# One more expert's rows summed in memory, and the sum read back in the last down phase

### What is the reference?

```python
def swiglu(x, wg, wu, wd):
    h = jax.nn.silu(jnp.einsum('bld,df->blf', x, wg)) * jnp.einsum('bld,df->blf', x, wu)
    return jnp.einsum('blf,fd->bld', h, wd)

def moe(x, w_router, wg, wu, wd):
    ...
    y = jnp.zeros(x.shape, jnp.float32)
    for e in range(N_EXPERTS):                      # 8 experts, top 2 of them per token
        y = y + gates[..., e:e + 1] * swiglu(x, wg[e], wu[e], wd[e]).astype(jnp.float32)
    return y.astype(x.dtype)

# in layer(): h = h + moe(hn, ...); then
gate = jax.nn.sigmoid(jnp.einsum('bld,de->ble', h, w_ple_gate[i]).astype(jnp.float32))
e = jnp.einsum('blp,pd->bld', p_l, w_ple[i]).astype(jnp.float32)
h = h + (gate * e).astype(h.dtype)
```

### What does the change do?

`BY_DMA` goes from 6 to 7: the seventh expert's rows are added in memory too. GpSimd reads the sum back after the seventh add; the transposes of the summed rows and the additions to `h` stand in d7, after its units 8, 9 and 10. The seventh expert's scatter in d7, its selection matrix and its residual rows are gone. One more pair of row numbers (`to_row`) is made.

```diff
-BY_DMA = NE - 2
+BY_DMA = NE - 1
...
-SUM_AFTER = {11: (0, 1), 12: (2, 3), 13: (4, 5), 14: (6, 7)}
-LAST_SCATTER_AFTER = {3: (0, 1), 5: (2, 3), 7: (4, 5), 9: (6, 7)}
+SUM_AFTER = {8: (0, 1), 9: (2, 3), 10: (4, 5, 6, 7)}
...
@@ TensorE, down
-                elif i == 0 and e < NE - 1:
-                    pe.wait_ge(h_added, DC)
...
@@ TensorE, experts
-                            if e == BY_DMA + 1 and i in SUM_AFTER:
-                                for m in SUM_AFTER[i]:
-                                    summed_columns(m)
                         else:
                             down(e, i)
...
-                            if e == NE - 1 and i in LAST_SCATTER_AFTER:
-                                for m in LAST_SCATTER_AFTER[i]:
-                                    scatter(NE - 2, m)
+                            if e == NE - 1 and i in SUM_AFTER:
+                                for m in SUM_AFTER[i]:
+                                    summed_columns(m)
...
@@ VectorE, slot_values
-                if p < BY_DMA // 2:
+                if p < (BY_DMA + 1) // 2:
...
@@ VectorE, y_out_lo
                 if e < BY_DMA:
                     return
-                if e == NE - 1:
-                    dve.wait_ge(sc_full, 2 * DC)
...
@@ VectorE, experts
-                            if e == BY_DMA + 1 and i in SUM_AFTER:
-                                for m in SUM_AFTER[i]:
-                                    scattered(BY_DMA - 1, m)
...
-                            if e == NE - 1 and i in LAST_SCATTER_AFTER:
-                                for m in LAST_SCATTER_AFTER[i]:
-                                    scattered(NE - 2, m)
+                            if e == NE - 1 and i in SUM_AFTER:
+                                for m in SUM_AFTER[i]:
+                                    scattered(BY_DMA - 1, m)
...
@@ GpSimd, add_rows
-                pool.wait_ge(rows_ready, (1, 3, 5)[e // 2])
+                pool.wait_ge(rows_ready, (1, 3, 5, 7)[e // 2])
...
@@ GpSimd, experts
                     for e in (2 * p - 2, 2 * p - 1):
                         add_rows(e)
+                add_rows(BY_DMA - 1)
                 pool.wait_ge(sum_added, 16 * BY_DMA)
```

### Where does the old version spend its time?

How to read it: one execution, slowest core, us unless ns; L and a number is a source line. 1 busy time by engine, 2 the same in 40 slices (tenths; PEclk the granted TensorE clock), 3 DMA queues, 4 the chain that set the end, 5 groups by cost and what they waited for, 6 DMA issues and landing times.

```text
span 931.6 us, 14292 instructions
## 1 busy us (share of the span) xinstructions
PE 896.3 (96%) x5873; PEld 778.6 (84%) x5873; DVE 703.8 (76%) x791; ACT 523.0 (56%) x585; POOL 201.2 (22%) x196
## 2 busy tenths in 40 slices
PE   6979999999999998989999999999999999999995
PEld 6979899999999998989887777777777777777795
DVE  6767485655565586767468998889898889898976
ACT  5312464443445355321446868777787878786763
POOL 5559131100110012568240410000100010010011
PEclk9989899999999999989899999999999999999998
DMA  9995357746675553964063999999999999999901
GB/s 317 303 305 149 87 182 198 187 136 214 181 188 165 182 181 103 277 169 153 20 239 131 394 356 377 373 398 389 387 371 396 358 386 375 404 360 385 328 1 48
DMA packets 123508, 236.46 MB, mean 254 GB/s; under 512 B 5699, under 2 KB 89827, under 8 KB 123265
## 3 DMA queue, kind: packets, MB, share of 16 engines
q1 hardware_dynamic: 117248, 215.46, 65.6%
q0 software_dynamic: 5472, 18.96, 7.9%
q10 hardware_dynamic: 720, 1.10, 0.4%
HBM read 226.34 MB, written 8.55 MB: 252 GB/s over the span
## 4 chain that ended last, share of the span: by engine, by line
PE 76%; DVE 12%; DMA 6%; ACT 3%; issue 2%; POOL 1%; DVEq 0%; SPq 0%; ACTq 0%; POOLq 0%
PE bank L704 12%; PE bank L705 12%; PE bank L706 12%; DVE wlo L1514 7%; PE bank L1049 6%; PE bank L1050 6%; PE bank L1051 6%; PE bank L1075 4%; PE bank L1074 4%; PE bank L1076 4%; DMA o<-qk 3%; ACT whi L1246 1%; DMA xt<-summed 1%; DMA summed<-ys,to_row 1%; PE bank L834 1%
## 5 line engine op out<-in xcount | busy, mean ns | idle before, releaser
L1514 DVE TENSOR_TENSOR wlo<-raw,whi 128x1408 fp32r<-128x1408 f32 (+2 forms) x292 | 468.5, 1636 | 92.5 <-ACT whi L1246 92.4
L1246 ACT ACTIVATE whi<-raw 128x1408 fp32r<-128x1408 f32 (+2 forms) x292 | 395.0, 1378 | 180.4 <-PE bank L706 95.1
L704 PE MATMUL bank<-xh,whi 128*128 128x264 f32 x672 | 196.2, 292 | 9.9 <-DVE xl L1525 8.4
L705 PE MATMUL bank<-xl,whi 128*128 128x264 f32 x672 | 194.1, 289 | 0.0
L706 PE MATMUL bank<-xh,wlo 128*128 128x264 f32 x672 | 193.9, 288 | 0.0
L1049 PE MATMUL bank<-whi,xeh 128*96 128x512 f32 (+1 forms) x384 | 143.8, 374 | 1.1 <-DVE wlo L1514 0.6
L1050 PE MATMUL bank<-wlo,xeh 128*96 128x512 f32 (+1 forms) x384 | 143.6, 374 | 0.0
L1051 PE MATMUL bank<-whi,xel 128*96 128x512 f32 (+1 forms) x384 | 143.2, 373 | 0.0
L704 PEld LDWEIGHTS bank<-xh,whi 128*128 128x128 f32 x672 | 130.4, 194 | 11.9 <-DVE wlo L1902 8.4
L705 PEld LDWEIGHTS bank<-xl,whi 128*128 128x128 f32 x672 | 130.4, 194 | 0.1
L706 PEld LDWEIGHTS bank<-xh,wlo 128*128 128x128 f32 x672 | 129.7, 193 | 0.0
(11 more groups left out here) (260 smaller groups left out, 1295.1 us busy)
## 6 DMA issues: line engine op xcount, KB each, us to landing
raw<-in_moe_w_gate SPq DMA_DIRECT2D x32, 1408.0 KB, 8.8
raw<-in_moe_w_up SPq DMA_DIRECT2D x32, 1408.0 KB, 9.3
raw<-in_moe_w_down SPq DMA_DIRECT2D x40, 1024.0 KB, 8.5
raw<-in_w_in SPq DMA_DIRECT2D x19, 1024.0 KB, 9.4
raw<-in_ffn_w_down SPq DMA_DIRECT2D x16, 704.0 KB, 5.0
raw<-in_ffn_w_gate SPq DMA_DIRECT2D x10, 1024.0 KB, 5.4
raw<-in_ffn_w_up SPq DMA_DIRECT2D x10, 1024.0 KB, 5.5
raw<-in_w_o SPq DMA_DIRECT2D x8, 1024.0 KB, 14.4
```

What stands on the lines that cost most here:

```text
L704: pe.matmul(out, w_hi, x_hi, start=start, stop=False)
L705: pe.matmul(out, w_hi, x_lo, start=False, stop=False)
L1246: act.activation(unit_hi(u), unit_raw(u), ACT.Copy).then_inc(hi_ready, 1)
L1514: dve.tensor_tensor(unit_lo(u), unit_raw(u), unit_hi(u).bitcast(F32), ALU.subtract).then_inc(lo_ready, 1)
```

### How fast was the old version?

| | before |
|---|---|
| median of 3 runs | 936.11 us (931.31 to 937.22) |
| the profiled execution: time, span | 933.4 us, 931.6 us |
| granted TensorE clock, mean | 0.979 of full speed |
| TensorE busy | 896.3 us (96%) |
| VectorE, ScalarE, GpSimd busy | 703.8 us (76%), 523.0 us (56%), 201.2 us (22%) |
| memory traffic | 236.46 MB, mean 254 GB/s |
| chain that ended last, by engine | PE 76%, DVE 12%, DMA 6%, ACT 3% |

### What was predicted before the run?

The prediction took TensorE to bound the kernel around the change, the expert sum's memory path just keeping up. Stall +6, removed matmuls and waiting -2.5, moved transposes +1 gave about +4.5 us: 940 us, range 933 to 946.

### What happened to the run time?

The edit cost 0.77% of the run time.

| | before | after |
|---|---|---|
| median | 934.89 us (931.3 to 940.17, 10 runs) | 940.37 us (938.45 to 946.98, 10 runs) |
| ratio | | 1.0077, 95% interval 1.0058 to 1.0096 |
| the profiled execution: time, span | 933.4 us, 931.6 us | 946.98 us, 944.8 us |
| granted TensorE clock, mean | 0.979 | 0.968 |
| TensorE, VectorE busy | 896.3, 703.8 us | 900.4, 702.2 us |

What follows compares the result with a forecast made beforehand.

Steps and rivals of the forecast that it cites:

- main term: Seventh expert's down phase: TensorE stands still for the sum's path through memory, booked at +6 us.
- The stall: Before the first transposes: path of 23.1 us behind nine down units of 12.4 us, TensorE idle 5 to 7 us.
- a cheaper read: Reading the sum back after the seventh add: estimated 5 to 7 us, against 10.59 us until the last read landed before.
- the weight transfers die out just there: Behind the seventh expert's down phase: weight traffic falls from 328 GB/s to 1, so the read should be cheaper.
- The removed matmuls: Seventh expert's scatter matmuls on TensorE go: four gaps of 0.49 us, about 2 us saved.
- some tenths of waiting: TensorE's wait at 842 us, at the first transposes of summed rows before the change: some tenths of a us saved.
- The moved transposes: 24 transposes move from the eighth expert's gate and up phase to its down phase: perhaps 1 us more.
- the last four: Last four columns of the moved transposes: TensorE and VectorE take turns on two banks, costing perhaps 1 us more.
- the sum, +6 - 2.5 + 1 = +4.5 us: Whole kernel: stall, less removed matmuls and waiting, plus moved transposes, about +4.5 us; bounds -2 and +9.

### Why was the prediction right in its main term, and what it left out?

The main cause of the slower time: the sum's path through memory (scaling the rows, the adding DMA, the read) now begins only when the seventh expert's down phase ends, and nine down units do not hide it. TensorE stood still for 6.7 us and then ran at half clock. With the table read back one add earlier (so that the sum lacks the seventh expert's rows), and every other piece of the change kept, the kernel took 932.3 us instead of 941.03 on the same chip (0.9982 and 1.0067 of the kernel before): the difference of the two ratios, about 8 us (each ratio is known to some 2 us), is the price of that one dependence.

Point by point:

- **The stall.** The prediction took 23.1 us for the path, 12.4 us for the nine units that cover it, expected a cheaper read and a stall of 5 to 7 us. Measured: a path of 19.0 us, units of 12.3 us (871.97 to 884.27), a stall of 6.7 us in both profiles of the changed kernel. The mechanism and its size held.
- **Why the path is shorter.** The prediction said that the weight transfers die out just there. They did not in time: 372 GB/s were still moved in the first 4 us of the stall. The prediction had left out that the phase without its transposes is 4.9 us shorter, so that the read starts that much sooner, while the memory traffic ends as late as ever: it falls below 100 GB/s some 68 us after the last hidden-row transposes of the sixth expert's down phase in both kernels (at 883 us before, at 889 in the changed kernel). The reads landed after 7.53 and, in the second profile, 6.54 us all the same; the estimate of 5 to 7 us was about right on a reason that holds only for the end of the read. The shorter read goes with its place: the three kernels that read the sum during the last expert's gate and up phase (the kernel before, the one with the early read, the one without the scatter) took 10.2 to 10.7 us until the slowest of its three transfers had landed, the three profiles with the read at the end 6.4 to 7.5. What exactly made it shorter was not isolated. The adding DMA did not change clearly: 8.04 and 9.05 us against 9.03.
- **The removed matmuls.** Predicted about 2 us, and some tenths of waiting. Without the seventh expert's scatter alone, the kernel before took 931.68 us: by its ratio of 0.9976, 2.2 us less, and 2.3 us less in the trace.
- **The moved transposes.** The prediction booked 1 us for moving them from the last expert's gate and up phase, which lost 4.9 us, to its down phase. In the trace, from the sixth expert's down phase to the end of the span, the changed kernel with the table read one add earlier was 1.4 us shorter than the kernel before, and the kernel before without the scatter 2.3 us shorter. The moved transposes thus cost 0.9 us, about as much as one wait of 0.88 us for an addition behind a weight residual. The size was right for a kernel without the stall; in the changed kernel the stall hides this wait, and nothing of the 1 us came on top. The reason was half right: TensorE did wait for VectorE with two banks, but before the second pair of columns and not in the last four, and because of a residual in VectorE's queue, not because of the turns themselves.
- **The step that failed** is the sum, +6 - 2.5 + 1 = +4.5 us: it has no term for the clock after the stall. While TensorE stood still the granted clock fell to 0.50 (1.2 of 2.4 GHz), and stayed there for 3.8 to 6 us of the work behind it. When the standstill was filled with 5.1 us of products without use, the clock stayed at 1.00 and the work from the first transpose to the next stage took 7.1 us instead of 8.7 and 9.7. That is 1.6 to 2.6 us that the prediction did not count. The run times alone do not separate this (940.2 and 941.03 us); the granted clock and the durations of the same matmuls do.

With that term the traces close. The changed kernel with the early read gained 1.4 us; add the stall of 6.7 us and subtract the 0.88 us wait that the stall hides: +4.4 us. The kernel with the filled standstill, whose clock stayed at 1.00, shows +4.3 over the same stretch. With 1.6 to 2.6 us for the clock the sum is +6.0 to +7.0 us, and the two profiles of the changed kernel show +6.1 and +7.0.

The forecast time of 940 us lies near the measured 940.37 us partly by luck: it was reckoned from a median of 936.11 us, and the kernel before has 934.89 us over ten runs. The sum of the prediction was +4.5 us; the shift was 7.2 us by the ratio, with an interval of 5.4 to 9.0, and 5.5 us between the medians.

The fall of the clock behind a pause is what the Trainium skill describes in "TensorE: Matmul & The Clock Gate", Part 1, "What's actually happening": the clock is halved by default and activity gives the full one. The trace agrees: 1.00 before the pause, down to 0.50 within it and still there behind it, 1.00 with products in its place.

The rule in "DMA: Bandwidth & Descriptors", "Rules for kernel authors", of the Trainium skill is to "Issue the DMA early, do compute, wait on its semaphore late". The two kernels show both sides of it: with twelve longer units in front of the wait the transposes waited 0.3 us, with nine shorter ones 6.7 us.

### What carries over to other kernels?

A detour through memory is as long as its chain of dependent steps, here 19 to 23 us for rows, add and read; count the independent work between the last producer and the first consumer before moving the detour nearer to the end. Saving 2.2 us of matmuls was not worth a dependence of 19.0 us with only 12.3 us of work to cover it. When a stall of TensorE as long as this one (6.7 us) is forecast, book the slower clock behind it as well: here another quarter to two fifths of the stall itself. Behind the waits of 0.88 and 1.67 us in these experiments the granted clock stayed at 1.00.

### What did the runs show of the hardware that was not expected?

The half clock lasted 3.8 us after the restart in one execution and 6 us in another, behind the same standstill of 6.7 us, so the price of the same pause differed by 1 us between executions. Products without use in the pause kept the clock at 1.00 but did not measurably shorten the run times: a gain of 1.6 to 2.6 us in the trace lies inside the intervals of eight and nine runs.
